# Grouped-query attention: probabilities turned in 32x32 squares on VectorE, with the squares exchanged through DRAM

### What does this kernel compute?

```python
def block_gqa_attention(q, k, v):
    B, S, H, hd = q.shape
    nblk = S // Q_BLOCK                       # 1024 // 128
    qg = q.reshape(B, nblk, Q_BLOCK, GQA_KV_HEADS, GQA_GROUP, hd).transpose(1, 0, 2, 3, 4, 5)
    scale = HEAD_DIM ** -0.5

    def one_block(qb):
        s = jnp.einsum('bqkgd,bskd->bkgqs', qb, k).astype(jnp.float32) * scale
        p = jax.nn.softmax(s, axis=-1).astype(v.dtype)
        return jnp.einsum('bkgqs,bskd->bqkgd', p, v)
```

### What was edited?

The probabilities of a head are no longer turned by TensorE. VectorE transposes each 32x32 square in place of its block; a store writes the squares of each head to a scratch tensor in DRAM, and four loads a step, one for each quarter of the partitions, bring the squares of both heads back in exchanged places. All of these go through one queue, and the loads of a step are issued when its stores have landed. The product with the values runs two steps behind instead of one and reads the loaded tile. The scores take turns in three pairs of PSUM banks, each head has one probability buffer instead of two, ScalarE divides the second head's probabilities by their sum, and `GQA_UNITS` gives four units to the first five steps of a group and three to the next four.

```diff
+    m.p_dram = nc.dram_tensor("scratch_p", [2, P, QUARTERS, 2 * TURN_RUN], F32, kind="Internal").ap()
...
-GQA_UNITS = [(2, 2)] * 8 + [(0, 1), (1, 0), (0, 1), (0, 0), (0, 1), (1, 0), (0, 1), (0, 0)]
-GQA_ROOTS = (4, 8)
+GQA_UNITS = [(2, 2)] * 5 + [(2, 1)] * 4 + [(0, 1), (1, 0), (0, 1), (0, 0), (1, 1), (1, 0), (0, 0)]
+GQA_ROOTS = (4, 9)
+GQA_LAG = 2
+TURN_RUN = NT * 32
...
-    b.prob = [[take(SEQ) for _ in range(2)] for _ in range(2)]
-    pieces = [take(HALF) for _ in range(5)] + [m.turned[:, n * HALF:(n + 1) * HALF] for n in range(3)]
-    b.probT = [[pieces[4 * n + 2 * head:4 * n + 2 * head + 2] for head in range(2)] for n in range(2)]
-    b.scratch = take(half_tiles * n_norm * HD)
+    b.prob = [take(SEQ) for _ in range(2)]
+    b.squares = [[take(SEQ) for _ in range(2)], [m.rows[:], m.w_sums[:].rearrange("p a n -> p (a n)")]]
+    b.probT = [take(2 * SEQ).rearrange("p (q h b n) -> p q h b n", q=QUARTERS, h=2, n=32) for _ in range(2)]
+    b.scratch = m.turned[:, 0:half_tiles * n_norm * HD]
...
+    def score_bank(i, head):
+        return 2 * ((2 * i + head) % 3)
...
+            for i in range(count):
+                g, n = divmod(i, 16)
+                here = m.p_dram[i % 2]
+                if i >= 2:
+                    sp.wait_ge(landed[i % 2], 64 * (i // 2))
+                for head in range(2):
+                    sp.wait_ge(turned, 2 * i + head + 1)
+                    sp.dma_start(here[:, :, head * TURN_RUN:(head + 1) * TURN_RUN],
+                                 turned_squares[i % 2][head].rearrange("p (g n) -> p g n", g=QUARTERS)).then_inc(written[i % 2], 16)
+                sp.wait_ge(written[i % 2], 32 * (i // 2 + 1))
+                if i >= 2:
+                    sp.wait_ge(weighed, i - 1)
+                for of in range(QUARTERS):
+                    sp.dma_start(probT[i % 2][of * 32:(of + 1) * 32].rearrange("p q h b n -> p q (h b n)"),
+                                 here[:, of, :].rearrange("(q p) n -> p q n", p=32)).then_inc(landed[i % 2], 16)
+                if n == GQA_ROOTS[1] and g + 1 < KV_HEADS:
+                    next_weights(g + 2)
...
-                    pe.wait_ge(exponent, 2 * i)
+                    pe.wait_ge(exponent, 2 * i - 1)
...
-            def turn(i, head):
-                pe.wait_ge(normalised, 2 * i + head + 1)
-                for half, (copied, turned) in enumerate(((copied_4, turned_4), (copied_5, turned_5))):
-                    if 2 * i + head:
-                        pe.wait_ge(copied, 2 * i + head)
-                    for b in range(4):
-                        last = pe.transpose(m.ps[:, 4 + half, b * P:(b + 1) * P],
-                                            prob[i % 2][head][:, half * HALF + b * P:half * HALF + (b + 1) * P],
-                                            ident(m))
-                    last.then_inc(turned, 1)
-
             def weigh(i):
                 g = i // 16
-                pe.wait_ge(copied_4, 2 * i + 2)
-                pe.wait_ge(copied_5, 2 * i + 2)
+                pe.wait_ge(landed[i % 2], 64 * (i // 2 + 1))
                 pe.wait_ge(v_ready, 2 * (g + 1))
                 if i:
                     pe.wait_ge(finished, i)
                 for b in range(NT):
                     for head in range(2):
                         last = pe.matmul(m.ps[64 * head:64 * head + 64, 6, 0:P], v[g % 2][:, b, :],
-                                         probT[i % 2][head][b // 4][:, b % 4 * P:(b % 4 + 1) * P], start=(b == 0), stop=(b == NT - 1))
+                                         probT[i % 2][:, :, head, b, :], start=(b == 0), stop=(b == NT - 1))
                 last.then_inc(weighed, 1)
...
-                turn(i, 0)
                 if i == GQA_LATE_STEP:
                     advance(first, 1)
                 advance(work, units_of(g, n)[0])
-                if i:
-                    weigh(i - 1)
-                turn(i, 1)
+                if i >= GQA_LAG:
+                    weigh(i - GQA_LAG)
                 if i == GQA_LATE_STEP:
                     advance(first, 1)
                 advance(work, units_of(g, n)[1])
-            weigh(count - 1)
+            for i in range(count - GQA_LAG, count):
+                weigh(i)
...
-            def copy_out(i, head):
-                act.wait_ge(turned_4, 2 * i + head + 1)
-                if i >= 2:
-                    act.wait_ge(weighed, i - 1)
-                act.copy(probT[i % 2][head][0], m.ps[:, 4, :]).then_inc(copied_4, 1)
-
             def exp(i, head):
                 act.wait_ge(found, 2 * i + head + 1)
-                if i >= 2:
-                    act.wait_ge(turned_5, 2 * (i - 2) + head + 1)
-                act.activation(prob[i % 2][head], banks(m, 2 * head), ACT.Exp, bias=top[:, column(i, head)],
+                if i:
+                    act.wait_ge(turned, 2 * (i - 1) + head + 1)
+                act.activation(prob[head], banks(m, score_bank(i, head)), ACT.Exp, bias=top[:, column(i, head)],
                                accum_out=total[:, column(i, head)]).then_inc(exponent, 1)
+
+            def normalise_second(i):
+                act.wait_ge(inverted, 2 * i + 2)
+                act.activation(prob[1], prob[1], ACT.Copy, scale=inverse[:, column(i, 1)]).then_inc(second_normed, 1)
...
-                copy_out(i, 0)
...
-                copy_out(i, 1)
+                if i + 1 < count:
+                    normalise_second(i + 1)
...
-                dve.tensor_reduce(top[:, column(i, head)], banks(m, 2 * head), AX.X, ALU.max,
+                dve.tensor_reduce(top[:, column(i, head)], banks(m, score_bank(i, head)), AX.X, ALU.max,
                                   negate=True).then_inc(found, 1)
 
-            def normalise(i, head):
+            def invert(i, head):
                 dve.wait_ge(exponent, 2 * i + head + 1)
                 dve.reciprocal(inverse[:, column(i, head)], total[:, column(i, head)]).then_inc(inverted, 1)
-                dve.wait_ge(inverted, 2 * i + head + 1)
-                p = prob[i % 2][head]
-                dve.tensor_scalar(p, p, inverse[:, column(i, head)], None, ALU.mult).then_inc(normalised, 1)
-
-            def copy_out(i, head):
-                dve.wait_ge(turned_5, 2 * i + head + 1)
+
+            def normalise_first(i):
+                dve.wait_ge(inverted, 2 * i + 1)
+                dve.tensor_scalar(prob[0], prob[0], inverse[:, column(i, 0)], None, ALU.mult).then_inc(first_normed, 1)
+
+            def turn(i, head):
+
+                dve.wait_ge((first_normed, second_normed)[head], i + 1)
                 if i >= 2:
-                    dve.wait_ge(weighed, i - 1)
-                dve.tensor_copy(probT[i % 2][head][1], m.ps[:, 5, :]).then_inc(copied_5, 1)
+                    dve.wait_ge(written[i % 2], 32 * (i // 2))
+                dve.transpose(turned_squares[i % 2][head].rearrange("p (g b n) -> p b g n", g=QUARTERS, n=32),
+                              prob[head].rearrange("p (b g n) -> p b g n", g=QUARTERS, n=32)).then_inc(turned, 1)
...
-            for head in range(2):
-                find_top(0, head)
-            for head in range(2):
-                normalise(0, head)
+            def top_and_first(i):
+                find_top(i, 1)
+                invert(i, 0)
+                normalise_first(i)
+                turn(i, 0)
+                invert(i, 1)
+
+            find_top(0, 0)
+            top_and_first(0)
             for i in range(count):
                 g, n = divmod(i, 16)
                 if i + 1 < count:
                     find_top(i + 1, 0)
-                    find_top(i + 1, 1)
-                copy_out(i, 0)
+                turn(i, 1)
                 if i + 1 < count:
-                    normalise(i + 1, 0)
-                copy_out(i, 1)
-                if i + 1 < count:
-                    normalise(i + 1, 1)
+                    top_and_first(i + 1)
                 if g + 1 < KV_HEADS and n in GQA_ROOTS:
                     sum_squares(g + 1, GQA_ROOTS.index(n))
-                if i:
-                    finish(i - 1)
-            finish(count - 1)
+                if i >= GQA_LAG:
+                    finish(i - GQA_LAG)
+            for i in range(count - GQA_LAG, count):
+                finish(i)
```

More of the change, by code:

```diff
@@ L2230, in units_of @@
 def units_of(g, n):
-    return (0, 4) if (g, n) == (0, GQA_LATE_STEP) else GQA_UNITS[n]
+    return (0, sum(GQA_UNITS[n])) if (g, n) == (0, GQA_LATE_STEP) else GQA_UNITS[n]
 def group_buffers(m):
@@ L2271, in grouped_query_stage @@
     loaded, tables = s["loaded_a"], s["loaded_b"]
-    (projected, evicted, squared, summed, rooted, roped, scored, found, exponent, inverted, normalised, turned_4,
-     turned_5, copied_4, copied_5, weighed, finished) = (s[f"signal_{n}"] for n in range(17))
+    (projected, evicted, squared, summed, rooted, roped, scored, found, exponent, inverted, first_normed, second_normed,
+     turned, weighed, finished) = (s[f"signal_{n}"] for n in range(15))
```

(30 more changed lines are left out.)

### What does the profiler show before the change?

How to read it: one execution, slowest core, us unless ns; L and a number is a source line. 1 busy time by engine, 2 the same in 40 slices (tenths; PEclk the granted TensorE clock), 3 DMA queues, 4 the chain that set the end, 5 groups by cost and what they waited for, 6 DMA issues and landing times. The chain is left out here.

```text
span 4187.4 us, 79536 instructions
## 1 busy us (share of the span) xinstructions
PE 3788.0 (90%) x34174; PEld 2362.3 (56%) x34174; DVE 2228.9 (53%) x3320; ACT 1046.5 (25%) x1804; POOL 968.4 (23%) x740
## 2 busy tenths in 40 slices
PE   8999999889999898999998999758999999899973
PEld 4555664445556645656555667535666665566641
DVE  5666565666666655666665222125657776422214
ACT  3443233134432311222210000004444531000002
POOL 4333221133323201000001333211312200333320
PEclk9999999999999999999998999878999999999997
DMA  4333221333331214454525999971000121699995
GB/s 132 96 120 108 72 84 67 90 95 101 106 102 42 112 61 100 75 92 78 132 97 198 420 407 391 422 319 25 16 16 1 41 83 76 276 420 382 415 422 232
DMA packets 239721, 682.77 MB, mean 163 GB/s; under 512 B 60515, under 2 KB 163811, under 8 KB 211719
## 3 DMA queue, kind: packets, MB, share of 16 engines
q1 hardware_dynamic: 218951, 635.55, 42.8%
q0 software_dynamic: 16896, 33.63, 2.2%
q10 hardware_dynamic: 3520, 8.44, 0.5%
HBM read 625.33 MB, written 56.34 MB: 163 GB/s over the span
## 5 line engine op out<-in xcount | busy, mean ns | idle before, releaser
L3156 DVE TENSOR_TENSOR sb_work<-sb_work,ps 128x256 f32<-128x256 f32 (+2 forms) x66 | 33.7, 510 | 671.4 <-ACT sb_work L3143 671.4
L3143 ACT ACTIVATE sb_work<-ps 128x256 f32<-128x256 f32 (+2 forms) x66 | 30.1, 456 | 997.6 <-PE ps L3111 997.6
L3042 POOL DMA_INDIRECT scratch_y<-sb_work,sb_w_sums x176 | 176.3, 1002 | 160.5 <-DVE sb_work L3169 110.3
L3126 PE MATMUL ps<-sb_work 128*32 128x256 f32 x3776 | 212.6, 379 | 0.0
L3111 PE MATMUL ps<-sb_work,sb_mixT 128*32 128x256 f32 x3136 | 184.8, 398 | 30.3 <-DMA sb_work<-moe_w_up 25.2
L3111 PE MATMUL ps<-sb_work,sb_xT 128*32 128x256 f32 x3136 | 175.6, 384 | 29.1 <-DMA sb_work<-moe_w_up 23.7
L2542 DVE TENSOR_REDUCE sb_cols<-ps 128x1 f32<-128x1024 f32 x128 | 150.7, 1219 | 84.8 <-PE ps L2353 84.7
L3036 POOL DMA_INDIRECT sb_xT<-scratch_h,sb_slots x88 | 91.0, 1034 | 443.9 <-DVE sb_xT L3151 248.9
L3036 POOL DMA_INDIRECT sb_mixT<-scratch_h,sb_slots x88 | 91.0, 1034 | 427.1 <-DVE sb_mixT L3151 248.5
L576 PE MATMUL ps<-sb_xT,sb_work 128*128 128x512 f32 x384 | 180.1, 603 | 4.7 <-DVE sb_work L1311 4.7
L576 PE MATMUL ps<-sb_mixT,sb_work 128*128 128x512 f32 x384 | 178.4, 598 | 4.7 <-DVE sb_work L1311 4.7
(11 more groups left out here) (566 smaller groups left out, 7930.9 us busy)
## 6 DMA issues: line engine op xcount, KB each, us to landing
sb_work<-moe_w_down SPq DMA_DIRECT2D x42, 2048.0 KB, 21.0
sb_work<-moe_w_gate SPq DMA_DIRECT2D x30, 2048.0 KB, 8.4
sb_work<-moe_w_up SPq DMA_DIRECT2D x30, 2048.0 KB, 13.5
sb_xT<-moe_w_gate SPq DMA_DIRECT2D x15, 2048.0 KB, 7.9
sb_xT<-moe_w_up SPq DMA_DIRECT2D x15, 2048.0 KB, 12.4
sb_mixT<-moe_w_gate SPq DMA_DIRECT2D x15, 2048.0 KB, 7.6
sb_mixT<-moe_w_up SPq DMA_DIRECT2D x15, 2048.0 KB, 13.3
sb_work<-w_in SPq DMA_DIRECT2D x56, 512.0 KB, 5.0
```

Source lines behind the costliest of these rows:

```text
L3042: return pool.indirect_dma_start(m.y_dram.rearrange("t (f n) -> (t f) n", f=QUARTERS), bass.IndirectOffsetOnAxis(index, 0), rows, None, bo ...
L3126: last = pe.matmul(strip_sums(y_bank(n), tile[j])[:, g, :], b.act_turned[n % 2][:, g, k, :], b.down[weights[n] % 3][:, k, j * 2 * P:(j + 1 ...
L3156: dve.tensor_tensor(act, act, strip_sums(2 + 2 * (n % 2))[:, 0:strips[n], P:2 * P], ALU.mult).then_inc(multiplied, 1)
```

### What were the times without the change?

| | |
|---|---|
| time, median of 3 runs | 4191.56 us (4191.27 to 4194.77) |
| span of the profiled execution | 4187.4 us |
| busy: TensorE, VectorE, ScalarE, GpSimd | 3788.0, 2228.9, 1046.5, 968.4 us |
| turns of the probabilities on TensorE (L2363) | 1024, from 2903.9 to 3417.0 us |
| a step with four units, from the scores of one (L2353) to those of the next | 3053.82 to 3064.85 us |
| in it, a run of eight turns to the next piece of work | 3055.74 to 3056.67 us |
| main DMA queue (hardware_dynamic) over the span | 635.55 MB, 42.8% of the span of 16 engines |
| DMA from 2893 to 3435 us | 11.79 MB, mean 22 GB/s |

### What was expected?

VectorE, at 8.0 us a step, was taken to bound most attention steps; +33 us (last 16 steps), -18 (first 48), +10 (end) and +13 (waits) made about +38 us, so 4230 us, between 4195 and 4285.

### Faster or slower?

New time over old: 1.0326, so slower.

The kernel became slower: 4329.08 us (median of 4 runs, 4326.08 to 4333.84) against 4192.85 us, a ratio of 1.0326 with a 95% interval of 1.0314 to 1.0338, or 136 us.

A forecast was written before the change was run, and what follows sets the result against it.

The forecast's parts named there:

- Slower: Whole kernel: the predicted direction, about +38 us to 4230 us, with a chance of 0.83.
- the largest term of the sum: Last 16 attention steps: VectorE's two new turns raise a step from 5.9 to 8.0 us, +33 us.
- VectorE's turns: Every attention step: two turns of 128x1024 at about 2.05 us each, bringing VectorE to 8.0 us.
- the price of the exchange: Every attention step: 2 MB at about 355 GB/s take 5.9 us, under VectorE's 8.0 us.
- The trip in series: Every attention step: loads wait for stores to land; waits of some 0.2 us a step add 13 us.
- The gain of TensorE: First 48 attention steps: 15 at 9.1 us and the rest at 8.0 take about 400 us, -18 us.
- The end: End of the attention stage: an exposed exchange and two steps of values add about 10 us.
- a side branch: Attention steps: if the exchange bounds them at 9 us, the kernel takes about 4280 us; no chance of its own.
- The other branch: Attention steps: turns near 1.1 us outside the expert stage's traffic, VectorE keeps 6 us, kernel about 4150 us; faster, chance 0.11.

### Why was the prediction wrong?

The kernel got 136 us slower because each of the 64 steps now sends 1 MB of squares to DRAM and fetches 1 MB back, and this exchange takes 9.7 us a step where the engines' own work in the last group takes 5.8. With the exchange alone left out the kernel took 4179.25 us, against 4329.08 with it and 4192.85 before. "Slower" was forecast, by 38 us and at most 92; the direction was right, the size was not, and the reason given was the wrong one. The direction came right in part by luck: the largest term of the sum, +33 us for VectorE's turns, is not in the runs.

- **The step that failed: the price of the exchange.** It was put at 5.9 us a step, from the main queue's mean rate of 355 GB/s, hidden under VectorE's 8.0 us but for 0.2 us of waits. It measured 7.4 us of transfers (283 GB/s) and 2.3 us of idle DMA engines. The transfers are the larger part: with only half of the squares moved, in the same number of transfers and the same order, the kernel took 4202.2 us, and 4194.65 us with as many packets of half the size (one run each). So it is bytes that cost, not packets. The mean rate fits the stores, which went at 331 to 342 GB/s; the loads went at 235 to 247. Why the loads are slower stays open.
- **The trip in series was seen and not priced.** That the loads wait for the stores to land was noted. But one engine issues both, in order: loads of one step, stores of the next, and then it waits for stores that stand behind those loads. Nothing of the exchange overlaps the trip that follows, about 1.4 us from the last packet of the stores to the first of the next loads. With the loads issued by ScalarE the step fell from 9.7 to 8.2 us and the kernel to 4284.73 us; that also made ScalarE wait, so the trip's own share of the time is not measured cleanly. It can't be the larger part: the transfers still took 7.5 us a step, above 5.8.
- **VectorE's turns were priced too high.** Two turns at 2.05 us, the price of the expert stage, were to bring it to 8.0 us a step. A turn took 1.24 us. The price came from instructions of the same size that read elements eight apart; read from consecutive elements, the same turns of the expert stage fell to 1.20 us. With no exchange VectorE did bound the last group's steps, but at 5.8 us, as little as before.
- **The gain of TensorE.** About 18 us were forecast for the first 48 steps. Without the exchange they did get 20 us shorter, though not as reckoned: steps with four units of the next group's projection mostly took 9.4 us for a forecast of 9.1, but one of the four steps with three units took 13.7 us for a forecast of 8.0, since there a projection tile waits for an eviction. With the exchange all of this was lost, and the 48 steps became 52 us longer.
- **The end.** An exposed exchange and two steps of values were put at 10 us. The time from the last scores to the last multiplication with the values rose by 23 us, as three exchanges were still to run there, one after the other.
- **The rivals.** The prediction warned of about 4280 us if the exchange bounds the steps at 9 us, just inside its range. This was the case that came, at 9.7 us, and so the time fell outside. It was a side branch with no chance of its own, beside a forecast in which VectorE was nearly as slow. The other branch, about 4150 us if a turn costs near 1.1 us, had the turn nearly right and the reason not: it was the spacing of the elements and not the traffic beside it. The time was far from it, since the exchange set the steps.

### What carries over to other kernels?

Price work that is moved onto the DMA engines per step of the loop and as a whole cycle (bytes at a rate measured for that kind of transfer, plus the landing of the first leg where one queue issues both legs) before comparing it with the engines' step. If the bytes alone take longer at that rate than the engines' step (here 7.4 against 5.8 us), hiding the trip is not enough: with the loads on a second queue the step was still 8.2 us. Take an instruction's price from one with the same access pattern, not only the same size.

### What did the runs show of the hardware?

VectorE's 32x32 turn of 128x1024 float32 took 1.20 to 1.24 us from consecutive elements and about 2.05 us from elements eight apart. The Trainium skill says in "SBUF — State Buffer", section "Door 1: The DMA port swizzle", that an access which crosses to a new 16-byte line pays a penalty, four float32 elements being one line; elements eight apart cross at each, and the trace agrees.

In each step of the last group no packet was under way for about 1.4 us between the last store and the first load that waited for it: 0.4 us to the issue of the loads and 1.0 us from there to their first packet. The Trainium skill puts the fixed part of a DMA at about 2.0 us in "DMA: Bandwidth & Descriptors", section "Anatomy of one DMA — SWDGE (gpsimd) path", most of it the receipt of the last write. The section is on transfers that GpSimd issues; of these, issued by SyncE, the trace shows less, 1.4 us, and the larger part of it after the loads' issue.

TensorE's granted clock fell to 0.73 of full speed in the last group, a mix of its two levels, 2.4 and 1.2 GHz, where the engine waited 2.6 to 4.6 us in every step for the loads. The product with the values then took 2.7 to 3.7 us and not 1.97. Without the exchange the clock was 1.00 there, with TensorE busy for 55 of 80 us.
